# Two attention stages: the division by the softmax total moves from the probabilities to the matrix that they are turned with

**Trace summary.** The page is one execution under the profiler, slowest core; times in us unless marked ns, Lnnn a source line. Parts: engine busy times, 40 slices in busy tenths (PEclk is TensorE's granted clock), DMA queues, the critical chain, the costliest instruction groups (busy, mean ns, idle before and its releaser), DMA issues.

```text
span 3120.2 us, 35482 instructions
## 1 busy us (share of the span) xinstructions
PE 2958.1 (95%) x14711; PEld 1939.7 (62%) x14712; DVE 821.1 (26%) x1908; ACT 368.5 (12%) x781; POOL 28.3 (1%) x56
## 2 busy tenths in 40 slices
PE   8989889989999999999989999999999999989999
PEld 6967678843333333333337887676788888756888
DVE  2536341222222222222222101542211111133210
ACT  1122230110000000000011000122000000012000
POOL 0000000000000000000000000000000000000000
PEclk9999999999999999999999999999999999987999
DMA  5122234459999999999983334221343334321340
GB/s 193 57 91 82 88 115 170 192 193 418 422 424 422 421 425 422 424 422 421 424 353 129 141 135 146 108 82 62 113 157 135 135 135 148 143 81 55 139 158 14
DMA packets 49530, 654.90 MB, mean 210 GB/s; under 512 B 5840, under 2 KB 8032, under 8 KB 10224
## 3 DMA queue, kind: packets, MB, share of 16 engines
q1 hardware_dynamic: 45248, 642.90, 51.6%
q0 software_dynamic: 3136, 9.38, 0.9%
q10 hardware_dynamic: 1040, 1.05, 0.1%
HBM read 652.26 MB, written 1.05 MB: 209 GB/s over the span
## 4 chain that ended last, share of the span: by engine, by line
PE 92%; DVE 4%; ACT 2%; issue 1%; DMA 1%; POOL 0%; PEldq 0%; DVEq 0%; PEld 0%; SPq 0%; ACTq 0%; POOLq 0%
PE bank L305 77%; PE bank L2073 2%; PE bank L1090 2%; PE bank L2045 2%; PE bank L2447 1%; DVE expert_x_slots L2177 1%; PE bank L2460 1%; PE bank L2051 1%; ACT expert_y_slots L2119 1%; PE bank L2303 1%; PE bank L2468 1%; PE bank L1342 1%; PE bank L736 0%; PE bank L726 0%; PE bank L2061 0%
## 5 line engine op out<-in xcount | busy, mean ns | idle before, releaser
L305 PE MATMUL bank<-ffn_x_gained,weight_ring 128*128 128x272 f32 (+1 forms) x2816 | 640.8, 390 | 9.3 <-DVE ffn_x_gained L2320 9.3
L305 PEld LDWEIGHTS bank<-ffn_x_gained,weight_ring 128*128 128x128 f32 x2816 | 536.4, 191 | 112.4 <-DVE ffn_x_gained L2320 11.0
L305 PE MATMUL bank<-weight_ring,expert_x_slots_t 128*64 128x512 f32 x2048 | 456.1, 598 | 0.0
L305 PE MATMUL bank<-x,first_weight_ring 128*128 128x256 f32 x1376 | 323.7, 392 | 28.9 <-DMA first_weight_ring<-weight_stream 12.8
L305 PEld LDWEIGHTS bank<-weight_ring,expert_x_slots_t 128*64 128x64 f32 x2048 | 141.9, 137 | 311.4 <-issue 311.4
L305 PE MATMUL bank<-ffn_h,weight_ring 128*128 128x272 f32 (+1 forms) x1408 | 322.0, 389 | 2.1 <-DVE ffn_up L2399 2.1
L305 PEld LDWEIGHTS bank<-x,first_weight_ring 128*128 128x128 f32 x1376 | 266.6, 196 | 73.1 <-issue 24.0
L305 PEld LDWEIGHTS bank<-ffn_h,weight_ring 128*128 128x128 f32 x1408 | 267.2, 190 | 54.0 <-DVE ffn_up L2399 3.8
L305 PE MATMUL bank<-weight_ring,expert_hidden_slots_t 128*64 128x512 f32 x1024 | 226.8, 595 | 0.0
L305 PE MATMUL bank<-even_hn,weight_ring 128*128 128x272 f32 x656 | 162.8, 405 | 4.4 <-DVE even_hn L2337 4.4
L2182 DVE TENSOR_TENSOR moe_rows<-moe_rows,bank 128x512 f32<-128x512 f32 x128 | 79.3, 681 | 330.9 <-PE bank L2073 330.9
(11 more groups left out here) (580 smaller groups left out, 2293.6 us busy)
## 6 DMA issues: line engine op xcount, KB each, us to landing
weight_ring<-weight_stream SPq DMA_DIRECT2D x276, 2048.0 KB, 9.1
first_weight_ring<-weight_stream SPq DMA_DIRECT2D x30, 2048.0 KB, 7.7
x<-x_t SPq DMA_DIRECT2D x1, 1024.0 KB, 5.8
out_t<-x ACTq DMA_DIRECT2D x1, 1024.0 KB, 4.7
c_ret_ret_q<-const_ret_q POOLq DMA_DIRECT2D x1, 544.0 KB, 5.2
c_ret_ret_k<-const_ret_k POOLq DMA_DIRECT2D x1, 544.0 KB, 5.7
c_odd_pool_inv<-const_pool_inv POOLq DMA_DIRECT2D x1, 544.0 KB, 3.8
c_hgrn_hgrn_levels<-const_hgrn_levels POOLq DMA_DIRECT2D x1, 512.0 KB, 3.6
```

The source lines that it names most:

```text
L305: ins = K.nc.tensor.matmul(out, lhsT, rhs, start=start, stop=stop)
```

**Starting point.**

- median of 3 runs: 3124.87 us
- the profiled execution's own time: 3121.96 us
- its span, from the first to the last instruction: 3120.2 us
- PE busy: 2958.1 us, 95%
- PEld busy (overlaps PE): 1939.7 us, 62%
- DVE busy: 821.1 us, 26%
- ACT busy: 368.5 us, 12%
- mean granted TensorE clock: 0.969

**Computes.**

```python
def dsa_attention(q, k, v, iq, ik, iw, top_k):          # even layer
    ...
        s = jnp.einsum('bqhd,bqkhd->bhqk', qb, kg).astype(jnp.float32) * dh ** -0.5
        s = jnp.where(valid[:, None], s, NEG)
        p = jax.nn.softmax(s, axis=-1).astype(v.dtype)
        return jnp.einsum('bhqk,bqkhd->bqhd', p, vg)

def swa_sinks(q, k, v, sinks):                          # odd layer
    ...
    s = jnp.einsum('bncgrd,bnkgd->bngrck', qg, kb).astype(jnp.float32) * dh ** -0.5
    s = jnp.where(valid[None, :, None, None, None, :], s, NEG)
    sink = jnp.broadcast_to(sinks.reshape(G, R).astype(jnp.float32)[None, None, :, :, None, None],
                            s.shape[:-1] + (1,))
    p = jax.nn.softmax(jnp.concatenate([s, sink], axis=-1), axis=-1)[..., :-1].astype(v.dtype)
    out = jnp.einsum('bngrck,bnkgd->bncgrd', p, vb)
```

**Modification.** DVE multiplies the 128x128 identity by the inverse totals, row by row, and writes the product into the score buffer of the turn, whose scores have been read by then. The probabilities stay as ACT wrote them. PE takes each tile of them as the stationary operand, as before, and that diagonal matrix as the moving one, in a matmul instead of a transpose.

```diff
@@ class Attention, tensor
             pe.wait_ge(*self.p_ready.take())
             for kt, (k0, kn) in enumerate(KEYS[qt]):
-                ins = nc.tensor.transpose(bank[2 + n % 2][0:kn, kt * P:(kt + 1) * P], self.p[:, n % 2, k0:k0 + kn], K.con["eye"][:, :])
+                ins = nc.tensor.matmul(bank[2 + n % 2][0:kn, kt * P:(kt + 1) * P], self.p[:, n % 2, k0:k0 + kn], self.s[:, n % 2, 0:P],
+                                       start=True, stop=True)
             ins.then_inc(*self.t_ready.post())
@@ class Attention, vector
-            b, to = n % 2, self.extent(qt)
+            b = n % 2
...
             then(dve.reciprocal(total, total))
-            dve.tensor_scalar(self.p[:, b, 0:to], self.p[:, b, 0:to], total, None, ALU.mult).then_inc(*self.p_ready.post())
+            dve.tensor_scalar(self.s[:, b, 0:P], K.con["eye"][:, :], total, None, ALU.mult).then_inc(*self.p_ready.post())
```

**Forecast.** TensorE bounds both attention stages, busy in the even, in a chain of waits with DVE in the odd. Odd passes 8.4 to 11.6 us plus even 4.5 to 6.2, less 0.7: 12 to 17 us slower, 3138 us, 3131 to 3143.

**Effect.** Run time went up by 0.62%.

The changed kernel takes 3143.56 us (median of 4 runs, 3143.3 to 3144.0) against 3124.16 us before, timed beside it (4 runs, 3122.57 to 3125.57): 19.4 us more, a ratio of 1.0062 with a 95% interval of 1.0048 to 1.0076. That is slower, as forecast, but half a microsecond above the range and well over the 13 us of the point. The profiled execution took 3143.30 us, its span is 3141.3 us.

What follows compares the result with a forecast made beforehand.

Steps and rivals of the forecast that it cites:

- the range: Whole kernel: predicted time between 3131 and 3143 us.
- the point: Whole kernel: the single predicted time, 3138 us, within a forecast loss of 12 to 17 us.
- DVE's gain: Odd attention stage: DVE's scaling over 128 columns saves 0.08 and 0.01 us a turn, at most 0.7 us over sixteen turns.
- The count of passes: Both attention stages: a true f32 product is two loads and two matmuls, so 40 odd and 43 even transposes double.
- The price of a pass: Both attention stages: an added PE pass costs 0.21 to 0.29 us at the halved clock, 0.105 to 0.145 at the full.
- the lower price: Odd stage: 0.21 us a pass, from a third tile making the transposes 0.90 instead of 0.69 us.
- the upper price: Odd stage: 0.29 us a pass, from ten value passes in 2.91 us.
- The way to the other side: Odd stage: added passes keep PE's clock full, transposes and scores halve, saving 14 us, about 3119 us; chance of faster 0.07.

**Why the direction was right and the size too small.**

**The main cause.** The kernel is 19.4 us slower because a transpose of f32 leaves one matmul record on PE (one pass, as the word is used here) and a true f32 product two, and PE is on the path in both attentions. With the products put in alone, against the plain identity, the kernel took 3142.49 us, 17.8 over before; with the scaled identity written but PE transposing as before, so that the division is left out of the result, it took 3123.12 us, which cannot be told from before. PE's records of the turning went from 83 to 166 and nothing else in its program changed in number. The further passes as such cost about 13 us: the kernel before, with every tile transposed twice, took 3137.74 us, 13.1 over before. The other 5 us or so are paid by products alone.

**DVE's gain.** The prediction put it at up to 0.7 us, all in the odd stage. DVE's part alone shortened the odd attention from 54.1 to 53.5 us and the even one not at all, and the odd attention is 66.1 us long with the products alone, 65.5 with the whole change. This was right.

**The count of passes.** The prediction read from the value and score products that a true f32 product leaves two records, and said that 40 and 43 passes would be added. They were. The Trainium skill, "TensorE: Matmul & The Clock Gate", section "Terms", says that transpose mode is four times faster for FP32; here the records doubled, and the turning of three tiles went from 0.90 to 1.76 us, so this case agrees with the direction and shows a factor of two.

**The price of a pass, the step that failed.** The prediction took 0.21 us from a third transpose in a row to 0.29 us from ten value passes in a row at the halved clock, and half of each at the full clock, which made 12 to 17 us after DVE's gain; its point, 13 us, lay near the lower price. Measured from the rows it is 12.0 us for 40 passes in the odd stage, 0.30 each, and 6.7 us for 43 in the even stage, 0.156 each: both a little above the upper price. The lower price is what a further transpose costs: with every tile transposed twice, as many passes as the products make, the odd stage was 8.5 us longer and the even one 4.7. What the point left out is paid once a turn, and only by products.

- *A stop before the short tile.* After products with 128 columns of weights, the load of the 16 columns starts only after 0.23 us without a load at the halved clock; the transposes of before had no such stop. In the even stage PE's matmuls start 0.21 us apart at this place and 0.11 elsewhere in the turn (at 2082.61, 2082.72 and, for the short tile, 2082.93 us). Loading 128 columns there instead took the stop away and made the odd stage 1.8 us and the even one 1.9 us shorter than with the change as it is, the two together 3.7. A change of width is not the only thing that goes with such a stop. The value products of the kernel before, whose loads keep 64 columns and go from 128 rows to 16 and back, have it too:

```profile
2846.20 0.28 PEld L2460 LDWEIGHTS bank<-swa_probs_t,odd_cv 16*64 16x64 f32 x2 [0.33 <-issue]
2846.81 0.72 PEld L2460 LDWEIGHTS bank<-swa_probs_t,odd_cv 128*64 128x64 f32 x4 [0.33 <-issue]
2847.86 0.28 PEld L2460 LDWEIGHTS bank<-swa_probs_t,odd_cv 16*64 16x64 f32 x2 [0.33 <-issue]
```

  With the two loads before them these are the ten passes in 2.91 us that gave the upper price of 0.29 us. It held three stops of 0.33 us and so came near the measured 0.30; the lower price, from transposes, held none.
- *The first load of a turn.* The load of the first tile's weights takes 0.29 us for a product and 0.18 for a transpose at the halved clock, and in the odd stage PE has no other work beside the attention. The first load and the first matmul of a turn show it, before

```profile
2801.72 0.18 PEld L2468 LDWEIGHTS bank<-c_eye,swa_probs 128*128 128x128 f32 x1 [0.52 <-DVE swa_probs L2544]
2801.72 0.48 PE L2468 MATMUL bank<-c_eye,swa_probs 128*128 128x128 f32 x1
```

and after:

```profile
2805.19 0.29 PEld L2468 LDWEIGHTS bank<-swa_scores,swa_probs 128*128 128x128 f32 x1 [2.05 <-DVE swa_scores L2545]
2805.20 0.58 PE L2468 MATMUL bank<-swa_scores,swa_probs 128*128 128x128 f32 x1 [1.71 <-DVE swa_scores L2545]
```

  These 0.10 us, sixteen times, are 1.6 us. This part is read from the traces and was not taken away by a run. It fits what is left: 12.0 us measured, less 8.5 for the passes and 1.8 for the stops, is 1.7. It also fits two runs that have the same number of passes and no stop: the turning takes 1.65 and 1.22 us with products whose short tile is 128 columns wide, 1.54 and 1.11 with doubled transposes, 0.11 a turn apart. In the even stage the same turns are 0.67 and 0.45 against 0.66 and 0.44, so there nearly nothing of it is paid.

So the sum that the rows give is 8.5 + 1.8 + 1.7 - 0.6 = 11.4 us in the odd stage and, with 4.7 for the passes, 1.9 for the stops and 0.1 left over, 6.7 in the even one: 18.1 us. The remaining 1.3 us of 19.4 are inside the interval of the ratio, 15 to 24 us, and are not explained by these rows. The two profiles are further apart, 21.3 us by their own times, as the profiled execution of before, 3121.96 us, is 2.2 under the median of its four runs, and the one after was 3.4 us late before its first turn. Between 700 and 800 us the granted clock, the last figure but two of these rows, was lower, in code that the change does not touch; before

```profile
700.00:800.00 100.00, 96.29 (x438) 30.84 (x436) 23.93 (x56) 7.89 (x13) 0.00 (x0) 1.00 0.99 412
```

and after:

```profile
700.00:800.00 100.00, 96.29 (x430) 30.64 (x428) 23.91 (x56) 7.89 (x13) 0.00 (x0) 0.98 0.98 401
2803.00:2873.00 70.00, 61.90 (x188) 33.57 (x188) 26.88 (x117) 17.81 (x74) 0.00 (x0) 0.50 0.00 0
```

The other two kernels with products were 3.7 and 4.0 us late before their first turn, the one with doubled transposes 0.3 early and the one with the scaled identity alone 1.0 late. That is one execution of each, while the kernel before went from 3120.83 to 3127.39 us in 13 runs; whether the delay is chance or hangs on the program is open.

**The way to the other side.** The prediction gave a small chance to the added passes lifting the clock of the odd stage. The last row above is that stage after the change: the clock is 0.50, the 1.2 GHz level, as it was, although PE is busy for 61.90 of 70 us with true products. The Trainium skill, "TensorE: Matmul & The Clock Gate", section "Part 4: PE-mode transpose", says that transposes do not count as busy time for the clock in the way that matmuls do; by that rule the exchange could have lifted the clock here, and it did not. PE still waits once a turn for DVE's chain, 15.6 us in 15 waits of its weight queue; whether that is what kept the clock down no run shows.

**What to carry to other kernels.**

Folding a scaling into a transpose is free only if the multiplication costs the matrix engine the same as the transpose. In f32 it does not: count the records that a transpose and a product of the same tile leave, and multiply by the turns before weighing the 0.01 to 0.08 us that the vector engine saves.

Price a product from products, not from a further transpose, and count what each burst pays once: the first weight load where nothing hides it, and the stop before a tile of another shape. Here the per-burst costs were about 5 of 19 us.

**What the runs showed of the hardware that was not expected.**

With true f32 products, a load of 16 columns after loads of 128 waited 0.23 us at the halved clock, and loading 128 columns instead of 16 was faster by 0.11 us a turn. With transposes of the same shapes there was no such wait, even when each was doubled (six in 1.54 us, against 1.76 us for the six passes of the products). The value products, also true f32, had stops of 0.33 us where their loads kept 64 columns and went from 128 rows to 16 or back.
